# Reordering the projection tiles around the start of block-sparse attention

**Trace summary.** The page is one execution under the profiler, slowest core; times in us unless marked ns, Lnnn a source line. Parts: engine busy times, 40 slices in busy tenths (PEclk is TensorE's granted clock), DMA queues, the critical chain, the costliest instruction groups (busy, mean ns, idle before and its releaser), DMA issues.

```text
span 970.3 us, 16929 instructions; the slowest of 8 cores (965.2 to 970.3 us)
## 1 busy us (share of the span) xinstructions
PE 930.4 (96%) x4992; PEld 472.7 (49%) x4992; DVE 585.4 (60%) x1072; ACT 459.6 (47%) x839; POOL 227.7 (23%) x233
## 2 busy tenths in 40 slices
PE   4998998999999999999999999999999999999996
PEld 1444554666666654444444444444444444444442
DVE  6849754663433333556468787763777666665756
ACT  2365676777777741245544555660004555553000
POOL 5734644411111132445213231310000000000000
PEclk9999999999999999999999999999999999999999
DMA  8963200431213269562456655598325444540221
GB/s 134 188 129 57 55 1 25 88 67 36 56 34 77 45 130 158 149 162 76 130 111 152 140 110 109 107 217 144 131 87 156 84 81 73 83 70 1 105 90 66
DMA packets 30970, 94.95 MB, mean 98 GB/s; under 512 B 4880, under 2 KB 8336, under 8 KB 30240
## 3 DMA queue, kind: packets, MB, share of 16 engines
q0 software_dynamic: 12688, 52.70, 32.1%
q1 hardware_dynamic: 18192, 41.17, 13.2%
HBM read 125.11 MB, written 16.78 MB: 146 GB/s over the span
## 4 chain that ended last, share of the span: by engine, by line
PE 87%; DMA 5%; DVE 2%; issue 2%; POOL 1%; SPq 1%; ACT 1%; DVEq 0%; POOLq 0%; ACTq 0%
PE ps L416 87%; DMA wm<-wm 3%; DMA xT<-xT 1%; DMA q<-hst 1%; SPq L413 1%; PE ps L420 1%; POOL P L436 1%; DVE t L436 1%; DVE hT L436 0%; DVE row L449 0%; DVE PT L855 0%; ACT abuf L433 0%; POOL hst L436 0%; POOL mix L436 0%; DVE row L436 0%
## 5 line engine op out<-in xcount | busy, mean ns | idle before, releaser
L416 PE MATMUL ps<-x1T,wgu 128*128 128x512 bf16 x1408 | 310.9, 379 | 4.1 <-DVE hT L436 2.2
L416 PEld LDWEIGHTS ps<-x1T,wgu 128*128 128x128 bf16 x1408 | 137.2, 98 | 171.1 <-issue 8.1
L449 DVE SCALAR_TENSOR_TENSOR cbuf<-abuf,small,cbuf 128x512 f32<-128x512 f32 x176 | 145.5, 827 | 100.0 <-ACT cbuf L433 90.1
L433 ACT ACTIVATE PT<-ps 128x512 bf16<-128x512 f32 (+1 forms) x288 | 154.3, 573 | 85.0 <-PE ps L416 77.8
L416 PE MATMUL ps<-xT,wm 128*128 128x512 bf16 x512 | 127.1, 381 | 3.3 <-DMA wm<-wm 3.3
L416 PE MATMUL ps<-PT,Vp 128*128 128x256 bf16 (+1 forms) x584 | 106.0, 265 | 4.5 <-DVE PT L855 4.3
L416 PE MATMUL ps<-q,k 72*128 72x256 bf16 x576 | 106.9, 266 | 2.1 <-DMA q<-hst 1.9
L433 ACT ACTIVATE abuf<-ps 128x512 f32<-128x512 f32 x88 | 52.4, 596 | 109.8 <-PE ps L416 109.8
L407 POOL DMA_DIRECT2D wgu<-wgu x44 | 23.9, 542 | 293.3 <-PE ps L416 285.6
L436 POOL TENSOR_TENSOR mix<-m,m 128x512 bf16<-128x512 f32 x32 | 41.6, 1299 | 178.3 <-DVE m L449 174.0
L416 PE MATMUL ps<-wdb,hT 128*128 128x512 bf16 x352 | 80.4, 379 | 0.0
(11 more groups left out here) (107 smaller groups left out, 1034.9 us busy)
## 6 DMA issues: line engine op xcount, KB each, us to landing
wgu<-wgu POOLq DMA_DIRECT2D x44, 512.0 KB, 5.4
wm<-wm POOLq DMA_DIRECT2D x16, 768.0 KB, 8.2
xres<-x SPq DMA_DIRECT2D x16, 512.0 KB, 4.5
x1s<-row SPq DMA_DIRECT2D x16, 512.0 KB, 3.1
row<-x1s SPq DMA_DIRECT2D x16, 512.0 KB, 7.7
out<-row SPq DMA_DIRECT2D x32, 256.0 KB, 2.0
wda<-wd POOLq DMA_DIRECT2D x5, 512.0 KB, 7.6
wdb<-wd POOLq DMA_DIRECT2D x3, 768.0 KB, 21.3
```

What stands on the lines that cost most here:

```text
L416: S.op("pe", lambda e: e.matmul(out, lhsT, rhs, start=start, stop=stop), reads=[lhsT, rhs], writes=[out])
L433: S.op("act", lambda e: e.activation(out=out, in_=in_, func=func, **kw), reads=rd, writes=[out])
L449: S.op(eng, lambda e: e.scalar_tensor_tensor(out=out, in0=in0, scalar=scalar, in1=in1, op0=op0, op1=op1), reads=rd, writes=[out])
```

**Starting point.**

| what | before |
|---|---|
| time, median of 3 runs | 971.28 us (970.56 to 972.38) |
| the profiled execution's own time | 971.86 us |
| its span, slowest core | 970.3 us (cores 965.2 to 970.3) |
| TensorE (PE) busy | 930.4 us, 96% |
| VectorE (DVE) busy | 585.4 us, 60% |
| ScalarE (ACT) busy | 459.6 us, 47% |
| GpSimd (POOL) busy | 227.7 us, 23% |
| chain of waits, share of PE | 87% |

**Reference program.**

```python
z = x @ w_in                                   # q, k, v | pool | gates
q, k = apply_rope(heads(z_q)), apply_rope(heads(z_k)); v = heads(z_v); u_pool = z_u
y_attn = moba_attention(q, k, v)               # own 256-block causally + top-3 past blocks
# multiscale_pool: group g, window w in (2, 4, 8, 16)
win_sum = cs[:, 1:, sl] - cs[:, start, sl]
outs.append(win_sum / count[None, :, None] - uf[:, :, sl])
...
mix = (g_attn * (y_attn @ w_branch_attn) + g_pool * (y_pool @ w_branch_pool)) @ w_out
x = layer_norm(ALPHA * x + mix)
x = layer_norm(ALPHA * x + conv_ffn(x))
```

**Change tried.** The pooling difference is emitted at the second tile end after its pooling tile instead of the first (except for the last one), and the pooling matrix product at the fourth instead of the third. Attention of chunk 0 is enabled after the first pooling tile, not before it. The first key pair of chunk 2 is emitted between the value tiles of chunk 1; the second comes where the first was. A value tile of chunk 2 and one of chunk 3 move up in front of a pooling tile. In chunk 3 the first key pair goes in front of the first pooling tile, and the mask rows of chunk 2 (`rows(2)`) come before the second key pair.

```diff
         def U(c, g):
             yield from u_tile(c, g)
-            defer(1, lambda: pool_sub(c, g))
-            defer(3, lambda: pool_mm(c, g))
+            defer(1 if (c, g) == (3, 3) else 2, lambda: pool_sub(c, g))
+            defer(4, lambda: pool_mm(c, g))
...
         next(late)
+        yield from U(0, 0)
         done.add(("R", 0))
-        for g in range(4):
-            yield from U(0, g)
-            yield from v_tile(1, g)
+        yield from v_tile(1, 0)
+        yield from U(0, 1)
+        yield from v_tile(1, 1)
+        yield from kq_pair(2, 0, 0)
+        yield from U(0, 2)
+        yield from v_tile(1, 2)
+        yield from U(0, 3)
+        yield from v_tile(1, 3)
         next(late, None)
         done.add(("R", 1))
 
         c = 2
-        yield from kq_pair(c, 0, 0)
+        yield from kq_pair(c, 1, 0)
         yield from U(1, 0)
         while ("A", 0) not in done:
             yield None
         yield from kq_pair(c, 0, 1)
         yield from U(1, 1)
-        yield from kq_pair(c, 1, 0)
-        yield from U(1, 2)
         yield from kq_pair(c, 1, 1)
         rope_load(3)
+        yield from U(1, 2)
+        yield from v_tile(2, 0)
         yield from U(1, 3)
         defer(2, lambda: gate_scores(2))
-        yield from v_tile(c, 0)
         for g in range(3):
+            yield from v_tile(c, g + 1)
             yield from U(c, g)
-            yield from v_tile(c, g + 1)
+        yield from v_tile(3, 0)
         yield from U(c, 3)
         c = 3
-        yield from v_tile(c, 0)
+        yield from kq_pair(c, 0, 0)
         yield from U(c, 0)
-        yield from kq_pair(c, 0, 0)
+        yield from v_tile(c, 1)
         yield from U(c, 1)
-        yield from v_tile(c, 1)
-        yield from kq_pair(c, 1, 0)
         rows(2)
         yield 2
+        yield from kq_pair(c, 1, 0)
         yield from U(c, 2)
```

**After the run.** New time over old: 1.0041, so close to no change.

The changed kernel is slower: 975.61 us median (975.26 to 975.89) against 970.75 us for the kernel before in the same job; ratio 1.0041, 95% interval 1.0030 to 1.0051, so 2.9 to 5.0 us longer; the two medians alone are 4.9 us apart. The forecast was 966.0 us.

A forecast was written before the change was run, and what follows sets the result against it. TensorE was taken to bound the changed stretch, so only its waits (9.7 us up to 420 us) could be won. Gains of 6.7 us less 1.5 left about 5.2 us: 966.0 us, range 961.0 to 970.8.

The forecast's parts named there:

- Starting attention a tile later gives the queries time to land: about 1.5 of 1.9 us.: At the first queries of attention, TensorE waits 1.9 us; a later start was to win back about 1.5 us.
- The key pair moves from a packed stretch into a light one.: Rope products leave 72–97 us for 54–72 us; with the later difference, about 3 of 4.3 us and 0.7 us back.
- The difference a tile later gives VectorE's wait back.: Pooling difference no longer precedes a causal minimum; with the moved pair, about 3 of 4.3 us and 0.7 us back.
- Chunks 2 and 3 reordered: 1.5 us back between 145 and 158 us.: TensorE loses 2.55 us there, mostly a rope wait; key pairs further apart were to return about 1.5 us.
- The late input costs up to a microsecond.: Third chunk's input lands by 61.5 us; moved pair may wait up to 1 us; with VectorE collisions, 1.5 us off.
- The strongest way to a slower time: Moved rope products hit first attention's causal minima; late input, later differences back up GpSimd and banks: about 974.5 us; slower 0.09.

**Why the prediction was wrong.**

The main cause is one line of the change: attention of the first chunk is enabled after the first pooling tile and not before it. With that line alone put back the changed kernel took 970.96 us instead of 975.61, a ratio of 1.0001 to the kernel before (0.9991 to 1.0011). In a kernel with the front order of before (no key pair of the third chunk among the value tiles of the second), the same line raised the time from 969.32 to 977.32 us (ratios to the kernel before 0.9975 and 1.0067). Even without the line none of the forecast 5.2 us is gained: the early key pair and the other moves of the front order take about what the later pooling difference gives.

- **"Starting attention a tile later gives the queries time to land: about 1.5 of 1.9 us."** This is the step that failed: it priced the line by one wait and put its effect on VectorE's queue at nothing. The wait for the queries did go (0.3 to 1.9 us by core before, none after). But the line shifts the whole stream of attention by a tile against the projection tiles, and for the next 140 us or so VectorE meets its differences, normalizations, rope products and causal minima in another order. With that line in, TensorE's waits from 130 to 205 us were 3.7 us on every core, and without it 1.6; from 50 to 130 us they were 8.6 us in the mean, and 6.6. That is 4.1 us of the 4.6 between the medians (3.9 by the ratios). The waits for the causal minimum alone were 8.2 to 9.8 us by core from 50 to 205 us with the line and 2.6 or 2.7 without it. The prediction read only VectorE's busy share, and a busy share doesn't tell in which order a queue stands.
- **The key pair moves from a packed stretch into a light one.** Wrong as well. VectorE's 9.18 of 18 us before 72 us were an average over an idle part and a full one: the first normalization of attention begins near 63 us, and the moved pair, whose input lands near 61.5 us, has its first rope product at 65.85 us, inside the full part. Another pair then followed at its old place. VectorE stayed at 23.1 of 25 us from 72 to 97 us. With attention early, the early pair together with the other moves of the front order costs about 2.5 us (ratio 1.0001 against 0.9975, intervals apart); with attention late, the kernel with it is the faster one (1.0041 against 1.0067, intervals that touch). So it has no fixed price either.
- **The difference a tile later gives VectorE's wait back.** The sign was right: alone it made the kernel 1.9 us faster (0.9980, 0.9970 to 0.9990). The mechanism was not the one forecast: waits for the causal minimum did not fall (4.3 us before, 4.8 with it, from 50 to 205 us), while the wait for a rope product near 156 us fell from 2.5 to 0.6 us. In the changed order no gain shows (974.34 without it, 975.61 with it; ratios 1.0025 and 1.0041, intervals that overlap).
- **Chunks 2 and 3 reordered: 1.5 us back between 145 and 158 us.** That loss did vanish (2.55 to 0 us), and 3.7 us appeared behind it, between 158 and 190 us, by the shift above. The reorder wasn't run alone. The later difference by itself had already taken the 2.5 us wait there down to 0.6, and with the reorder added to it the time was the same (969.32 against 969.63 us, both from one job).
- **The late input costs up to a microsecond.** About right in size: 0.3 to 1.5 us by core. It, too, hangs on the shifted line: with attention early, no core waits for it.
- The strongest way to a slower time named collisions of rope products with causal minima, late input and later differences. The collisions and the late input are in the trace; that later differences back up GpSimd and the banks was not shown. The shift that arranged the collisions wasn't named, and the chance given to slower, 0.09, was far too low for a kernel in which VectorE is busy nine tenths of a stretch (22.76 of 25 us).

The line costs more with the front order of before (8.0 us by the medians, 8.9 by the ratios) than in the changed order (4.6 and 3.9). TensorE's waits from 50 to 205 us account for about 5.6 and 4.1 us of that, by the means over the cores. Much of the rest of the larger price stands in the granted clock. With the line and the front order of before, the slowest core spent 976.4 us, without the line 967.6. Its waits from 50 to 205 us were 12.5 us against 8.3, and in that stretch its clock fell to a mean of 0.72 in three windows of 6 us, without the line in none. By an estimate from these numbers that is 4.2 us of waits and 5.0 us of clock (three times 6 us, 0.28 of each) for a difference of 8.8 us. What stays open is why the waits grow more in one order of tiles than in the other, and why the clock falls behind some long waits and on some cores only.

**What to carry to other kernels.**

When two streams of work are interleaved in program order, starting one of them a tile later changes every meeting of the two from there on. Price such a line by the queue of the engine that serves both (here VectorE between normalizations and minima), over the whole length of the overlap, and not by the one wait it removes. And before work is moved into a stretch with a low busy share, look where in that stretch the idle time lies and when the moved work can first start.

**What the runs showed of the hardware.**

On the slowest core of the changed kernel, 47 causal minima of 128x256 took 0.27 to 0.29 us each; 17 others, which began during an addition or subtraction of GpSimd, took 0.27 to 1.35 us, with a median of 1.05. GpSimd's sums with attention early:

```profile
159.84 1.51 POOL L436 TENSOR_TENSOR P<-U 128x527 f32<-128x527 f32 x1
161.50 2.26 POOL L436 TENSOR_TENSOR P<-P 128x525 f32<-128x525 f32 x2
165.77 1.06 POOL L436 TENSOR_TENSOR P<-U 128x527 f32<-128x527 f32 x1 [2.02 <-DVE PLt L449]
```

The minimum at 160.35 us, during the first of them, took 1.15 us, and the one at 165.55, when GpSimd was idle, 0.28; the difference at 158.67, begun during a rope sum of GpSimd, took 1.76 us against 0.67 at 164.95. The Trainium skill, "SBUF — State Buffer", section "Who interferes with whom", says that a VectorE instruction with two inputs in SBUF contends with a GpSimd instruction that reads SBUF; the trace agrees, with these durations. This stretching may account for the 5.1 us by which VectorE was busier in the changed kernel, but not by itself for the loss: with the front order of before VectorE was busy 589.1 us, against 585.4 in the kernel before, and the time was 0.25% shorter.

TensorE's granted clock fell behind some of the long waits. Windows of the changed kernel around the wait of 1.85 us that ended at 173.60 (start:end, length, busy us and count of PE, PEld, DVE, ACT and POOL; then the granted clock, the DMA share and GB/s):

```profile
170.00:174.00 4.00, 2.15 (x16) 1.14 (x15) 2.19 (x6) 2.70 (x6) 3.37 (x4) 1.00 0.01 2
174.00:178.00 4.00, 4.00 (x16) 2.04 (x15) 1.01 (x5) 1.88 (x3) 0.00 (x0) 0.57 0.78 123
178.00:182.00 4.00, 4.00 (x30) 2.66 (x29) 2.69 (x5) 2.06 (x4) 0.00 (x0) 1.00 1.00 161
```

For most of the middle window the clock was at the lower of its two levels, 1.2 instead of 2.4 GHz (0.57 in the mean), and 16 matrix products were done where the next window, with another mix of products, has 30. Only one of the eight cores shows this here; five others show it between 80 and 90 us, and the kernel before has it on four of its eight cores behind its 2.51 us wait. A long wait can so cost its own length and, by an estimate from the clock of this window (0.43 of 4 us), about 1.7 us more.
